# One more modulation chunk between a layer norm's sums and the input step, and the wait for the memory's store moved to the feed-forward

**Trace summary.** One profiled execution on the slowest core, in us unless ns is written; L12 is line 12 of the kernel. 1 busy time (PEld: TensorE's weight loads), 2 busy tenths in 40 slices (PEclk: granted clock), 3 DMA queues, 4 the chain that ended last, 5 costly groups with the idle time before them and its releaser, 6 DMA issues.

```text
span 1430.4 us, 21572 instructions
## 1 busy us (share of the span) xinstructions
PE 1363.8 (95%) x8986; PEld 1131.5 (79%) x8986; DVE 801.1 (56%) x1264; ACT 556.9 (39%) x735; POOL 24.5 (2%) x85
## 2 busy tenths in 40 slices
PE   6999999979999999999999799999999999999996
PEld 2678777669999977787876599999977777877673
DVE  1667314464454445662263653554555668999896
ACT  2351111054433224421111343343334546677764
POOL 6000000000000000000000000000000000000000
PEclk9899999999999999999999799999999999999998
DMA  9643764575544553348233543663655768999991
GB/s 319 196 142 124 253 223 145 196 240 164 172 147 161 170 183 102 133 150 244 83 120 96 168 142 96 195 196 97 199 184 194 248 204 286 311 351 364 322 344 51
DMA packets 205301, 275.85 MB, mean 193 GB/s; under 512 B 7816, under 2 KB 136098, under 8 KB 205205
## 3 DMA queue, kind: packets, MB, share of 16 engines
q1 hardware_dynamic: 193216, 263.62, 55.8%
q10 hardware_dynamic: 11988, 10.86, 2.6%
HBM read 268.16 MB, written 6.30 MB: 192 GB/s over the span
## 4 chain that ended last, share of the span: by engine, by line
PE 89%; DVE 6%; DMA 3%; ACT 1%; issue 1%; SPq 0%; DVEq 0%
PE bank L1120 17%; PE bank L945 10%; PE bank L946 10%; PE bank L947 10%; PE bank L975 7%; PE bank L977 6%; PE bank L976 6%; PE bank L1015 4%; PE bank L1067 2%; PE bank L1201 2%; PE bank L1213 2%; DMA out_dram<-SD 1%; PE bank L1209 1%; PE bank L1075 1%; DMA raw<-in_w_ada_dram 1%; PE bank L1030 1%
## 5 line engine op out<-in xcount | busy, mean ns | idle before, releaser
L724 DVE TENSOR_TENSOR lo_raw<-raw,hi 128x2048 fp32r<-128x2048 f32 (+2 forms) x112 | 229.4, 2055 | 101.4 <-ACT hi L1673 62.7
L1673 ACT ACTIVATE hi<-raw 128x2048 fp32r<-128x2048 f32 (+2 forms) x112 | 193.4, 1727 | 113.6 <-PE bank L977 78.3
L1120 PE MATMUL bank<-UM,raw 128*128 128x288 f32 x896 | 227.8, 410 | 0.0
L945 PE MATMUL bank<-UH,hi 128*128 128x288 f32 x704 | 209.7, 298 | 10.0 <-DVE UL L2066 8.5
L1120 PEld LDWEIGHTS bank<-UM,raw 128*128 128x128 f32 x896 | 169.2, 192 | 49.9 <-issue 5.8
L947 PE MATMUL bank<-UL,hi 128*128 128x288 f32 x704 | 207.6, 295 | 0.0
L945 PEld LDWEIGHTS bank<-UH,hi 128*128 128x128 f32 x704 | 132.6, 188 | 10.5 <-issue 10.3
L947 PEld LDWEIGHTS bank<-UL,hi 128*128 128x128 f32 x704 | 133.1, 189 | 0.0
L946 PE MATMUL bank<-UH,lo 128*128 128x288 f32 x432 | 128.0, 296 | 0.0
L2073 DVE TENSOR_TENSOR lo<-raw,hi 128x2048 fp32r<-128x2048 f32 (+1 forms) x34 | 75.8, 2230 | 81.1 <-ACT hi L1866 50.0
L975 PE MATMUL bank<-hi,UGH 128*128 128x512 f32 (+9 forms) x288 | 111.7, 388 | 0.0
(11 more groups left out here) (460 smaller groups left out, 2446.0 us busy)
## 6 DMA issues: line engine op xcount, KB each, us to landing
raw<-in_w_ada_dram SPq DMA_DIRECT2D x48, 1024.0 KB, 5.8
raw<-in_w_in_dram SPq DMA_DIRECT2D x28, 1024.0 KB, 7.7
raw<-in_w_exp_gate_dram SPq DMA_DIRECT2D x26, 1024.0 KB, 5.4
raw<-in_w_exp_up_dram SPq DMA_DIRECT2D x26, 1024.0 KB, 6.9
raw<-in_w_exp_down_dram SPq DMA_DIRECT2D x16, 1024.0 KB, 5.1
raw<-in_w_exp_down_dram SPq DMA_DIRECT2D x16, 768.0 KB, 4.6
raw<-in_w_ff_gate_dram SPq DMA_DIRECT2D x11, 1024.0 KB, 5.4
raw<-in_w_ff_up_dram SPq DMA_DIRECT2D x11, 1024.0 KB, 5.4
```

Source lines behind the costliest of these rows:

```text
L724: dve.tensor_tensor(lo_x[g % XRAW][:, 0:XG[g][2] * XG[g][3]], x_raw(g), hi_x[g % XSPLIT][:, 0:XG[g][2] * XG[g][3]].bitcast(F32), ALU.subtr ...
L945: pe.matmul(out, wh, xh, start=start, stop=False)
L1120: mm = pe.matmul(bank[t][:, 0:N], w_[:, d, t * P:t * P + P], x_, start=(d == 0), stop=(d == KT - 1))
L1673: act.activation(hi_x[q][:, 0:XG[g][2] * XG[g][3]], x_raw(g), ACT.Copy).then_inc(S("x_hi_made"), 1)
```

**Starting point.**

| what | value |
|---|---|
| time, median of three runs | 1430.41 us (1429.75 to 1436.78) |
| the profiled execution's own time | 1432.16 us |
| its span | 1430.4 us |
| TensorE busy | 1363.8 us (95%) |
| VectorE busy | 801.1 us (56%) |
| ScalarE busy | 556.9 us (39%) |
| chain that ended last, by engine | PE 89%, DVE 6%, DMA 3%, ACT 1%, issue 1% |
| modulation weights | 48 loads of 1024.0 KB |

**Reference program.**

```python
for l in range(DEPTH):
    mod = jax.nn.silu(c) @ prm['w_ada'][l] + prm['b_ada'][l]
    sh1, sc1, g1, sh2, sc2, g2 = jnp.split(mod[:, None, :], 6, axis=-1)
    u = x * (1 + sc1) + sh1
    m, cb, db, s = mixer(u, conv_bufs[l], dn_bufs[l], s0s[l], ...)
    x = layer_norm(DEEPNORM_ALPHA * x + (1 + g1) * m, prm['ln_g'][l, 0], prm['ln_b'][l, 0])
    u = x * (1 + sc2) + sh2
    f = dense_ffn(u, ...) if l % 2 == 0 else moe_ffn(u, ...)
    x = layer_norm(DEEPNORM_ALPHA * x + (1 + g2) * f, prm['ln_g'][l, 1], prm['ln_b'][l, 1])
```

**Modification.** In layer 0 the chunk after `c1`, in layer 1 the chunk after the second pair of tiles of the output projection, is taken out; in both layers one chunk is put between `lnv` and `nu`. Its `ada` stands ahead of `nu`, its `adaT` behind `u`. The number of chunks stays the same. In layer 0 the wait for the stores of the memory moves from `nu` to the start of the feed-forward on VectorE; in layer 1 it stays.

```diff
         one('c1')
         if l == 0:
-            more_ada()
             filler()
         filler()
         one('c2')
...
-            if m == 1 or (l == 0 and m == 2):
+            if l == 0 and m in (1, 2):
                 more_ada()
             if m == 2:
                 one('sd_out')
...
         more_ada()
         s.append(('lnv', l, 0))
         flush()
+        more_ada()
         s += [('nu', l, 0), ('u', l, 1)]
+        flush()
         if l == 0:
             s += [('ffn', l), ('lnm', l, 1)]
...
                         dve.wait_ge(S("nsc_stored"), 32 * (l + 1))
-                        dve.wait_ge(S("sd_stored"), 16 * (l + 1))
-                        dve.wait_ge(S("sp_stored"), 16 * (l + 1))
+                        if l == 1:
+                            dve.wait_ge(S("sd_stored"), 32)
+                            dve.wait_ge(S("sp_stored"), 32)
...
                 elif k == 'ffn':
+                    dve.wait_ge(S("sd_stored"), 16)
+                    dve.wait_ge(S("sp_stored"), 16)
```

**Estimate beforehand.** The prediction took TensorE to bound the kernel where the chunks are taken out. It summed 4.4 + 7 - 5.5 = 5.9 us, plus some 0.4 us for late first weights, to 1436.7 us, range 1432 to 1441.

**Outcome.** Run time went up by 0.57%.

| | before | changed |
|---|---|---|
| time, median of four runs each | 1430.70 us | 1439.26 us |
| range of the runs | 1429.75 to 1436.78 us | 1438.36 to 1441.15 us |
| span of the profiled execution | 1430.4 us | 1437.5 us |
| TensorE busy | 1363.8 us (95%) | 1363.6 us (95%) |

The ratio is 1.0057, with a 95% interval of 1.0039 to 1.0074: the changed kernel is slower by 0.57%. TensorE does the same work in both; the 7.1 us of span are idle time that it gained.

A forecast was written before the change was run, and what follows sets the result against it.

The forecast's parts named there:

- 2.74 us for each chunk with its turn: Where chunks are taken out, TensorE works back to back: 2.74 us saved per layer, about 5.5 us in both.
- 4.4 us for the later start of the feed-forward: Layer 0: the feed-forward's first matmul waits for VectorE's late bank 5 read, starting near 311.1 instead of 306.68.
- the vanished wait of 2.65 us for the store: Layer 0: VectorE's 2.65 us wait for the store goes, so its input step ends at about 310.8 instead of 313.42.
- an estimate of 0.4 us for its first weights: Feed-forward's first weights queue behind two more loads: some 0.4 us more, an estimate.
- its strongest way to slower by more: Router's matmuls all keep the slow pace (7.9 us) and first weights reach ScalarE 2 us late, holding the norm: about 1439.5 us.
- 7 us for a router that begins behind the input step: Layer 1: tables and router's 16 matmuls follow VectorE's step, ending near 798.5 to 799.9 instead of 791.97; 7 us taken.
- the likeliest case: Whole kernel: time within 0.5% of the kernel before, chance 0.48, against slower 0.44 and faster 0.08.

**Why the time rose, and where the prediction was right and wrong.**

**The main cause.** The chunk put between the norm's sums and the input step is turned into bank 5, one of TensorE's eight output buffers, and VectorE, which walks the steps in order, reads that bank only behind its whole input step (at 308.74 us in layer 0, at 791.67 in layer 1). The feed-forward and the experts begin by waiting until that bank has been read, though neither fills it at its start. With that wait moved to the first use of bank 5 in both places, and nothing else changed, the kernel took 1426.03 us instead of 1439.26: 13.2 us, more than the whole loss of 8.6 us. With it moved in the feed-forward alone it took 1432.35 us, in the experts alone 1432.18 us, so each place carries about 7 us. The prediction named this wait and its two places before the run.

**What the removed chunks give back.** The prediction took 2.74 us for each chunk with its turn, out of a stretch where TensorE works back to back. In layer 0 the stretch from the first matmul of the mixer's step `c1` to the norm's mean fell from 74.51 us (216.24 to 290.75) to 71.65 (215.95 to 287.60), by 2.86. In layer 1 the stretch from the output projection's first partial sum to the mean fell from 27.23 us (746.83 to 774.06) to 24.39 (749.64 to 774.03), by 2.84. This step held.

**Layer 0.** The prediction set 4.4 us for the later start of the feed-forward, the vanished wait of 2.65 us for the store counted in, and an estimate of 0.4 us for its first weights, which queue behind two more loads. From the mean to the first matmul the trace shows 21.68 us instead of 15.93, 5.75 us more. The 4.4 held, since 5.75 less the 1.33 us told of next leaves 4.42; the 0.4 was the term mis-sized. ScalarE began the high part of the first block at 287.42, after 9.91 us of idle time that ended with that block's load, and the squares that feed the sums stand behind it on that engine. So the sums began 3.87 us after the mean (287.60 to 291.47) instead of 2.54 (290.75 to 293.29): 1.33 us. In the kernel before that piece of ScalarE was done in time, and the squares waited for VectorE alone. The timeline of the kernel before:

```profile
288.53 1.91 ACT L1665 ACTIVATE hi<-raw 128x2048 fp32r<-128x2048 f32 x1 [7.88 <-PE bank L1120]
...
290.75 0.46 DVE L2374 TENSOR_SCALAR LNM<-bank 128x288 f32<-128x288 f32 x1 [1.39 <-PE bank L1026]
...
292.04 2.69 ACT L1855 ACTIVATE XSQ<-xT 128x576 f32<-128x576 f32 x4 [0.29 <-DVE xT L2378]
...
293.29 4.15 PE L1319 MATMUL bank<-XSQ,ones 128*128 128x288 f32 x16
```

The same load had been issued there 13.85 us ahead of the mean (276.90) and 3.69 us ahead of the 2 MB store of the memory (280.59), and it landed in 5.4 us; the load issued beside that store (280.06) took 10.7 us. In the changed kernel four loads of modulation weights, not two, stand right ahead of it on its queue; it was issued 10.68 us ahead of the mean (276.92), beside the store (277.44), and took 10.39 us in the chain of work that ended last. The size varies: in the three kernels with a wait for bank 5 moved, which have the same loads, the sums came 0.67 to 1.55 us later than in the kernel before; in the kernel before with only the store's wait moved, whose loads are the old ones, they began 2.53 us after the mean. The prediction had this lateness, at 2 us, in its strongest way to slower by more. ScalarE's piece did begin 2.04 us later against the mean, and 1.33 of that reached the sums.

Of the chain of the changed kernel, start, duration and piece:

```profile
276.92 10.39 DMA raw<-in_w_ff_gate_dram
287.42 1.92 ACT hi L1666
289.35 1.28 ACT L1688
291.47 4.12 PE bank L1320 x16
```

The Trainium skill's page "DMA: Bandwidth & Descriptors", section "Queues, rings and completion order", states that each DMA engine takes turns, packet by packet, among the queues that it has work for. The trace agrees so far as both slow loads, of 10.39 and 10.7 us, fell into the time of the store, which another queue carried; no run here took the store away.

**Layer 1.** The prediction took 7 us for a router that begins behind the input step, with its end at 798.5 to 799.9. It ended at 799.52, and from the mean to the logits' copy it took 25.52 us (774.03 to 799.55) instead of 17.95: 7.57 us. The ends of that stretch in the timeline of the kernel before:

```profile
774.06 0.46 DVE L2374 TENSOR_SCALAR LNM<-bank 128x288 f32<-128x288 f32 x1 [1.39 <-PE bank L1026]
...
792.01 0.39 ACT L1892 COPY LG<-bank 8x288 f32<-8x288 f32 x1 [0.81 <-PE bank L1389]
```

The mechanism was right and the size 0.6 us short. About as much lies in the tables that TensorE makes ahead of the router: they took 1.30 us (792.31 to 793.61) at a granted clock of 0.50, after 7.18 us of idle time, where the kernel before took 0.74 (782.17 to 782.91). The router's 16 matmuls did not all keep the slow pace: they took 5.98 us, and the granted clock from 796 to 800 us was 0.82.

**The sum.** Predicted were 4.4 + 0.4 + 7 less twice 2.74, 6.3 us by its terms, or 1436.7 us. The trace gives 5.75 + 7.57 - 2.86 - 2.84 = 7.6 us, against 7.1 us of span. The measured 1439.26 us lies within the range of 1432 to 1441, but the likeliest case, a change within half a per cent, was missed by little: the ratio is 1.0057, its interval from 1.0039 to 1.0074. The step that failed is the size of two terms: 0.9 us for the late weights and 0.6 us in layer 1 were missing. The medians lie 8.6 us apart, 1.5 us more than the spans, as the profiled execution of the kernel before, at 1432.16 us, was that much slower than its median of 1430.70; against the later 25 runs of that kernel the loss is 8.0 us.

**What was hidden.** Without the wait the same change is worth having: the kernel with both waits moved is faster than the one before, ratio 0.9955 (0.9938 to 0.9972). In the kernel before with the store's wait moved alone it was 0.9987 (0.9975 to 0.9999), so the larger part of the gain is left for the chunks, as a difference of two runs. By the trace the moved wait for bank 5 has nothing to give in the kernel before: VectorE had read that bank at 298.27 and at 781.58 us, and what released the feed-forward's first matmul (306.68) was the low part of its input and what released the router (785.00) was `U`; no run moved that wait there. The idea of filling TensorE's idle time was sound; the place of the chunk's last, tiny step, 0.19 us on VectorE, turned it round.

**What to carry to other kernels.**

When work is moved into an idle stretch, follow it to its last consumer on every engine: a step of 0.19 us that stands behind a long step in another engine's order can hold the whole next stage through a shared buffer. A wait for all buffers at the head of a stage is cheap only as long as nothing is still due in them; put each wait at the buffer's first use. And count the loads that the moved work brings along, since they go ahead of loads that somebody waits for.

**What was not expected of the hardware.**

Where the chunk stands right ahead of the router, TensorE's clock stayed up. In the kernel before the router ran its first three microseconds wholly at a granted clock of 0.50, the lower level of 1.2 GHz, after some 2 us of idle time, and the next four at 0.63 on average; its profile by stretches, with TensorE's busy time first and the granted clock ahead of the last two columns:

```profile
785.00:788.00 3.00, 3.00 (x7) 0.84 (x8) 3.00 (x9) 1.25 (x2) 0.00 (x0) 0.50 0.00 0
```

In the changed kernel with bank 5's wait moved in the experts alone, the chunk, its turn and the tables end shortly before the router begins at 785.79, and the same view shows the full 2.4 GHz:

```profile
786.00:789.00 3.00, 2.05 (x9) 0.63 (x8) 3.00 (x10) 0.86 (x2) 0.00 (x0) 1.00 0.00 0
```

From the norm's mean to the logits it took 17.45 us there and 17.95 in the kernel before. But it took 17.45 us too in the kernel before with only the store's wait moved, which has no chunk there and whose router also began at 0.50 (785 to 788) and then ran at 0.96 (788 to 792). So the full clock at the start gained nothing against that run: the router waits for `U` either way.

The changed kernel's feed-forward, which begins after 9.28 us of idle time, does its first matmuls at the lower level:

```profile
308.00:312.00 4.00, 2.72 (x11) 2.75 (x12) 0.93 (x2) 0.00 (x0) 0.00 (x0) 0.50 0.58 174
312.00:316.00 4.00, 4.00 (x30) 4.00 (x29) 0.00 (x0) 0.00 (x0) 0.00 (x0) 0.90 0.38 131
```

Their starts are 0.24 us apart there (309.66, 309.90) and 0.133 us at the higher level (30 gaps from 312.92 to 316.92); each of these matmuls has a weight load of its own. The Trainium skill's page "TensorE: Matmul & The Clock Gate", section "Wait — 56ns, not 53.3ns?", puts back-to-back matmuls at the number of columns divided by 1.2 GHz, or by 2.4 GHz plus about 2.5 ns; for 288 columns an estimate from it is 240 and 122.5 ns. The trace agrees at the lower level and is a little above it at the higher.
